# The first six input projections of each mixer as three products of rounded halves

## The diff under test

The first six input chunks of each mixer are computed as `hi*xhi + lo*xhi + hi*xlo`. For each of them the order of chunks has a second place of the ring (`take_both`), into which ScalarE writes the rounded weights (`win_high`); VectorE writes the low half over the weights themselves (`win_low`). The tokens are split ahead of the mixer as they are ahead of a feed-forward step, and are also kept whole for the later chunks. The first chunk is multiplied in three passes, by what is ready. The high halves of the first two chunks stand on ScalarE ahead of the norm's squares, and their low halves on VectorE ahead of the residual sums; the others stand between the tokens, the row work and the convolutions. The l2 sums stay where they are in TensorE's order.

```diff
@@ -46,6 +46,7 @@
 FFN_ORDER = [c for p in range(FT // 2 + 1) for c in
              ((("w13", 2 * p), ("w13", 2 * p + 1)) if p < FT // 2 else ()) + ((("w2", p - 1),) if p else ())]
 AFTER_MS = {"p8.0": 0, "p8.1": 1, "p9.0": 2, "p9.1": 3}
+SPLIT_WIN = [12, 0, 1, 2, 3, 4]
 MOD_AT = {13 + i: (i // 2, i % 2) for i in range(16)}
 ROW_A, ROW_B, ROW_I, ROW_F = 0, 32, 64, 96
 
@@ -486,14 +487,48 @@
                 def half(o, h):
                     return o[64 * (h % 2):64 * (h % 2) + 64, :]
 
-                def project(o, w, ch, t, first=False):
+                def project(o, w, ch, t):
                     for k in range(KT):
-                        if first:
-                            eng.wait_ge(*step_of("xmt", m, k))
                         if ch < 13:
                             mm(o, w[:, k, P * t:P * t + P], xa[:, k, XS], k == 0, k == KT - 1)
                         else:
                             mm(o, xa[:, k, T + P * t:T + P * t + P], w[:, k, 0:o.shape[1]], k == 0, k == KT - 1)
+
+                def project_halves(o, both, ch, t):
+
+                    (hi, lo), at_t = both, slice(P * t, P * t + P)
+                    for k in range(KT):
+                        if ch < 13:
+                            mm(o, hi[:, k, at_t], xhi[:, k, :], k == 0, False)
+                            mm(o, lo[:, k, at_t], xhi[:, k, :], False, False)
+                            mm(o, hi[:, k, at_t], xlo[:, k, :], False, k == KT - 1)
+                        else:
+                            mm(o, xhi[:, k, at_t], hi[:, k, :], k == 0, False)
+                            mm(o, xhi[:, k, at_t], lo[:, k, :], False, False)
+                            mm(o, xlo[:, k, at_t], hi[:, k, :], False, k == KT - 1)
+
+                def project_first(both):
+
+                    hi, lo = both
+                    for k in range(KT):
+                        eng.wait_ge(*step_of("xh", m, k))
+                        for t in range(2):
+                            mm(bank(1, 256 * t, 256 * t + 256), hi[:, k, P * t:P * t + P], xhi[:, k, :], k == 0 and t == 0, False, free=True)
+                    eng.wait_ge(vector_done, step("wlow", m, 0))
+                    for k in range(KT):
+                        for t in range(2):
+                            mm(bank(1, 256 * t, 256 * t + 256), lo[:, k, P * t:P * t + P], xhi[:, k, :], False, False, free=True)
+                    for k in range(KT):
+                        eng.wait_ge(vector_done, step("xl", m, k))
+                        for t in range(2):
+                            mm(bank(1, 256 * t, 256 * t + 256), hi[:, k, P * t:P * t + P], xlo[:, k, :], False, k == KT - 1, free=True)
+
+                def weight_halves(i, ch):
+
+                    no = take_both("win", l, ch)
+                    if i:
+                        eng.wait_ge(vector_done, step("wlow", m, i))
+                    return tiles(low[:, (no + 1) % RING, :], 256), tiles(low[:, no % RING, :], 256)
 
                 def weights(i, ch):
                     w = tiles(take("win", l, ch), 256)
@@ -513,8 +548,8 @@
                     if kind == "p":
                         ch, t = [int(x) for x in what.split(".")]
                         if t == 0:
-                            held_w[:] = [weights(6 + WIN_LATER.index(ch), ch), held[0]]
-                        project(beside(s, 256 if ch < 15 else 128), held_w[0], ch, t)
+                            held_w[:] = [(weight_halves if ch in SPLIT_WIN else weights)(6 + WIN_LATER.index(ch), ch), held[0]]
+                        (project_halves if ch in SPLIT_WIN else project)(beside(s, 256 if ch < 15 else 128), held_w[0], ch, t)
                         if t:
                             held[0] = held_w[1]
                             release()
@@ -583,9 +618,12 @@
                     at["n"] += n
 
                 for i, ch in enumerate(WIN_FIRST):
-                    w = weights(i, ch)
-                    for t in range(2):
-                        project(bank(1 + i, 256 * t, 256 * t + 256), w, ch, t, i + t == 0)
+                    both = weight_halves(i, ch)
+                    if i == 0:
+                        project_first(both)
+                    else:
+                        for t in range(2):
+                            project_halves(bank(1 + i, 256 * t, 256 * t + 256), both, ch, t)
                     release()
                     found["proj", m, i] = found["chunk", held[0]]
                     if i == 4:
@@ -1376,8 +1414,6 @@
                 for t in kts:
                     act(o[:, t], i[:, t], ACT.Identity, *(key if t == kts[-1] else ()),
                         scale=scale[:, t:t + 1], bias=bias[:, t:t + 1]).then_inc(scalar_done, 1)
-                    if key and key[0] in ("xm_a0", "xm_a1", "xm_a2", "xm_a"):
-                        found["xmt", key[1], t] = (scalar_done.name, done.count)
 
             def whole(m, c):
 
@@ -1390,6 +1426,13 @@
                     eng.wait_ge(tensor_done, step("oa" if c < 3 else "acc", m - 1))
                 eng.wait_ge(landed[n % RING], loads(n))
                 act(whi(m, c), tiles(ring[:, n % RING, :], 256), ACT.Copy, "whole", m, c).then_inc(scalar_done, 1)
+
+            def win_high(m, i):
+
+                n = found["chunk_no", "win", m // 3, SPLIT_WIN[i]][1]
+                eng.wait_ge(landed[n % RING], loads(n))
+                eng.wait_ge(*step_of("chunk", n + 1 - RING))
+                act(low[:, (n + 1) % RING, :], ring[:, n % RING, :], ACT.Copy, "wround", m, i).then_inc(scalar_done, 1)
 
             def highs(m, i, scale, bias, kts):
 
@@ -1444,6 +1487,9 @@
                 if to_ffn:
                     whole(m + 1, 0)
                     whole(m + 1, 1)
+                elif m < 5:
+                    win_high(m + 1, 0)
+                    win_high(m + 1, 1)
                 for q in range(4):
                     eng.wait_ge(vector_done, step("cen", m, q))
                     act(ff_sq[:, 512 * q:512 * q + 512], ff_cen[:, 512 * q:512 * q + 512], ACT.Square, "sq", m, q).then_inc(scalar_done, 1)
@@ -1456,18 +1502,16 @@
                     context(1)
                     return
                 co = aux[:, (m + 1) % 2, :]
-                if to_ffn:
-                    for t in range(4):
-                        eng.wait_ge(vector_done, step("xn0", m, t) if t < 2 else step("xn", m, 1))
-                        highs(m + 1, tiles(ff_cen, 256), co[:, 16:24], co[:, 24:32], range(t, t + 1))
-                    eng.wait_ge(vector_done, step("xn", m, 3))
-                    tokens(m + 1, tiles(ff_cen, 256), co[:, 16:24], co[:, 24:32])
-                    for c in range(2, 4):
+                for t in range(4):
+                    eng.wait_ge(vector_done, step("xn0", m, t) if t < 2 else step("xn", m, 1))
+                    highs(m + 1, tiles(ff_cen, 256), co[:, 16:24], co[:, 24:32], range(t, t + 1))
+                eng.wait_ge(vector_done, step("xn", m, 3))
+                tokens(m + 1, tiles(ff_cen, 256), co[:, 16:24], co[:, 24:32])
+                for c in range(2, 4):
+                    if to_ffn:
                         whole(m + 1, c)
-                else:
-                    for t in range(4):
-                        eng.wait_ge(vector_done, step("xn0", m, t) if t < 2 else step("xn", m, 1))
-                        affine(m, xa[:, :, XS], tiles(ff_cen, 256), co[:, 16:24], co[:, 24:32], range(t, t + 1), ("xm_a0", "xm_a1", "xm_a2", "xm_a")[t], m + 1)
+                    else:
+                        win_high(m + 1, c)
                 g0_, b0_ = COLS["ln_g"][0] + 8 * m, COLS["ln_b"][0] + 8 * m
                 affine(m, res[:, :, XS], tiles(ff_cen, 256), cols[:, g0_:g0_ + 8], cols[:, b0_:b0_ + 8], range(0, 4))
                 eng.wait_ge(vector_done, step("xn", m, 3))
@@ -1577,8 +1621,11 @@
                 act(rcoef[:, 0:1], col("row_log", l), ACT.Exp, "rco", m).then_inc(scalar_done, 1)
                 eng.wait_ge(scalar_done, done.count)
                 act(r_ln, r_ln, ACT.Ln, "rln", m, bias=1.0).then_inc(scalar_done, 1)
+                win_high(m, 4)
                 for t in range(6):
                     silu(t)
+                    if t == 1:
+                        win_high(m, 5)
                 eng.wait_ge(scalar_done, done.count)
                 act(g_sq, W(QKV, 1536), ACT.Square, "l2sq", m).then_inc(scalar_done, 1)
                 one_table()
@@ -1990,8 +2037,12 @@
                 eng.wait_ge(vector_done, done.count)
                 for t in kts:
                     ts(o[:, t], i[:, t], scale[:, t:t + 1], MUL, bias[:, t:t + 1], ADD, *(key if t == kts[-1] else ())).then_inc(vector_done, 1)
-                    if key:
-                        found["xmt", key[1], t] = (vector_done.name, done.count)
+
+            def win_low(m, i):
+
+                n = found["chunk_no", "win", m // 3, SPLIT_WIN[i]][1]
+                eng.wait_ge(scalar_done, step("wround", m, i))
```

(12 more changed lines are left out.)

## What the kernel has to compute

```python
def layer(x):                                  # twice
    x = layer_norm(ALPHA * x + 0.5 * (1 + g0) * swiglu(modulate(x, ...), w13, w2), ...)
    x = layer_norm(ALPHA * x + (1 + g1) * token_mixer(modulate(x, ...), w_in, w_out, ...), ...)
    x = layer_norm(ALPHA * x + 0.5 * (1 + g2) * swiglu(modulate(x, ...), w13, w2), ...)

def token_mixer(h, w_in, ...):
    p = h @ w_in                               # split into the inputs of three mixers
    qkv = causal_conv_silu(p_gdn, conv)        # 4 taps, per column
    q, k = l2norm(q), l2norm(k)                # then the gated delta rule, and two attentions
```

## The kernel as it stood

| what | value |
|---|---|
| median of 3 runs (lowest to highest) | 1824.52 us (1821.23 to 1829.62) |
| the profiled execution: its time, its span | 1824.79 us, 1823.0 us |
| busy TensorE, VectorE, ScalarE | 1739.7 us (95%), 1238.7 us (68%), 706.6 us (39%) |
| granted TensorE clock, mean | 0.99 |
| DMA, bytes moved and mean rate | 326.58 MB, 179 GB/s |
| start to start of two convolved tiles on VectorE, second mixer | 2.07 us |

### Profiler output for the unedited kernel

The page is one execution under the profiler, slowest core; times in us unless marked ns, Lnnn a source line. Parts: engine busy times, 40 slices in busy tenths (PEclk is TensorE's granted clock), DMA queues, the critical chain, the costliest instruction groups (busy, mean ns, idle before and its releaser), DMA issues. The chain is left out here.

```text
span 1823.0 us, 29529 instructions
## 1 busy us (share of the span) xinstructions
PE 1739.7 (95%) x12600; PEld 1505.6 (83%) x12600; DVE 1238.7 (68%) x1896; ACT 706.6 (39%) x945; POOL 0.2 (0%) x4
## 2 busy tenths in 40 slices
PE   2999999999999999999999999999989999999998
PEld 2999988878999989998888789999834556747898
DVE  6877754855877777675657558987795778426744
ACT  2433243323643363334342254342421345224344
POOL 0000000000000000000000000000000000000000
PEclk9999999999999999999999999999999999999999
DMA  9877732342577738674325336775274000221102
GB/s 391 348 280 276 277 116 93 140 185 113 206 290 278 306 126 298 234 276 186 139 71 198 128 140 255 299 262 223 105 292 157 1 28 19 108 112 47 47 24 93
DMA packets 47650, 326.58 MB, mean 179 GB/s; under 512 B 5024, under 2 KB 8224, under 8 KB 8480
## 3 DMA queue, kind: packets, MB, share of 16 engines
q1 hardware_dynamic: 47520, 324.69, 46.8%
HBM read 323.62 MB, written 1.05 MB: 178 GB/s over the span
## 5 line engine op out<-in xcount | busy, mean ns | idle before, releaser
L329 PE MATMUL ps<-xa,ring 128*128 128x256 f32 (+1 forms) x1568 | 401.9, 415 | 14.4 <-ACT xa L1360 6.2
L329 PE MATMUL ps<-xhi,low 128*128 128x256 f32 x1536 | 407.3, 281 | 0.0
L329 PEld LDWEIGHTS ps<-xa,ring 128*128 128x128 f32 x1568 | 299.2, 193 | 110.6 <-issue 67.0
L329 PE MATMUL ps<-xhi,whi_wk 128*128 128x256 f32 x1072 | 297.6, 289 | 39.6 <-ACT xhi L1360 38.8
L1360 ACT ACTIVATE wk<-ps 128x256 f32<-128x256 f32 (+4 forms) x221 | 109.6, 503 | 495.8 <-PE ps L329 426.6
L329 PE MATMUL ps<-xlo,whi_wk 128*128 128x256 f32 x1072 | 290.6, 280 | 0.0
L329 PEld LDWEIGHTS ps<-xhi,low 128*128 128x128 f32 x1536 | 280.7, 189 | 0.2
L1360 ACT ACTIVATE whi_wk<-ring 128x2048 fp32r<-128x2048 f32 x100 | 191.5, 1918 | 162.9 <-DMA ring<-in_stream_dram 95.8
L329 PEld LDWEIGHTS ps<-xhi,whi_wk 128*128 128x128 f32 x1072 | 204.0, 195 | 41.2 <-issue 40.9
L1924 DVE TENSOR_TENSOR low<-ring,whi_wk 128x2048 fp32r<-128x2048 f32 (+1 forms) x101 | 228.5, 2264 | 6.6 <-ACT whi_wk L1360 6.6
L329 PE MATMUL ps<-wk 64*64 64x64 f32 (+10 forms) x2712 | 210.3, 262 | 5.8 <-ACT wk L1360 4.3
(11 more groups left out here) (124 smaller groups left out, 2337.6 us busy)
## 6 DMA issues: line engine op xcount, KB each, us to landing
ring<-in_stream_dram SPq DMA_DIRECT2D x302, 1024.0 KB, 5.4
ring<-in_cond_dram SPq DMA_DIRECT2D x2, 1024.0 KB, 5.5
tab<-in_tab_dram SPq DMA_DIRECT2D x1, 1440.0 KB, 20.7
res<-in_xt_dram SPq DMA_DIRECT2D x1, 1024.0 KB, 17.5
res<-in_ct_dram SPq DMA_DIRECT2D x1, 1024.0 KB, 10.8
out_dram<-wk SPq DMA_DIRECT2D x4, 256.0 KB, 2.5
cond<-in_cond_dram SPq DMA_DIRECT2D x1, 512.0 KB, 4.4
tab<-in_wg_dram SPq DMA_DIRECT2D x1, 512.0 KB, 5.7
```

Source lines behind the costliest of these rows:

```text
L329: last[0] = nc.tensor.matmul(o, l, r, start=start, stop=stop, skip_group_check=free)
```

## A guess before measuring

VectorE was to become the limit, 6.4 us a chunk against TensorE's 5.7. Of at most 15 us gain, only the sixth chunk's 0.9 us a mixer, 1.8 us in both, would remain: 1822.5 us, range 1815 to 1829.

## Measured

Run time stayed within half a per cent, up by 0.25%.

| kernel | median, us | ratio to before, 95% interval |
|---|---|---|
| before | 1825.28 | 1 |
| changed | 1830.82 | 1.0025 [1.0018, 1.0032] |

The change makes the kernel 0.25% slower by the ratio; the medians are 5.5 us apart. One of the 20 executions of the changed kernel took 2203.73 us at a mean granted clock of 0.75; it counts in the median, but not in the ratio. The page of the changed kernel shows the counts that moved: fp32r products in place of f32 ones (192 more records of TensorE), with VectorE 1273.6 us busy instead of 1238.7, and one slice of the span with a lower granted clock of TensorE, which the page before did not have (the line PEclk has one digit a slice).

A forecast was written before the change was run, and what follows sets the result against it.

The forecast's parts named there:

- The step that failed: TensorE, each mixer: four chunks' gain ends in the wait for the squares; the sixth keeps 1.25 less 0.35, about 0.9 us.
- The wait itself: TensorE after its fifth chunk in program order: waits for the normalisation's squares, about 6 us long.
- TensorE's price of a chunk: Mixer input chunks: 48 products at 0.12 us take about 5.7 us; a first chunk waiting for tokens' halves, 7.6 us.
- VectorE as the limit: Mixer chunks: low half 2.28 us plus convolution 4.1 us makes 6.4 us on VectorE against TensorE's 5.7.
- Two low halves ahead of the mixer: VectorE ahead of the mixer: two low halves push the residual sums back by about 0.7 us.
- The time of the squares: VectorE reaches the normalisation's squares at 887.0 us, after 20.5 us of work from about 866.5; before, 886.7.
- The way to the other side: ScalarE's roundings and low halves late one more chunk: wait grows 5 us a mixer, 1834 us; slower by over 0.5%, 0.07.

## Review

### Why the prediction was wrong

The prediction was a gain of 1.8 us; measured was a loss of 0.25% by the ratio, about 4.6 us, and 5.5 us between the medians.

- **Main cause.** The l2 sums are the sums of squares of the first convolved tiles, and TensorE waits for the squares. VectorE, which makes the low halves between its convolutions, lets the squares come hardly earlier than before (0.20 us in the first mixer), so TensorE, faster at its chunks, now stands for 5.16 us in the first mixer and 4.89 us in the second. Behind that wait its granted clock falls to the lower level, and l2 takes 5.46 and 4.31 us instead of 2.75. With the wait filled by unneeded products the clock stayed at 1.00 there in both mixers, and the kernel took 1824.64 us, 0.9995 [0.9985, 1.0004] of the kernel before, against 1.0025 with the wait idle. From the start of l2 to the broadcast products that end this stretch, some 16 us behind it, the two mixers then took 4.4 us less. With l2 put behind the sixth chunk, so that there is work in place of the wait, the kernel took 1816.23 us.
- **The step that failed** is the last one of the sum: four chunks' gain ends in the wait, and the sixth chunk, behind it, keeps its own, about 0.9 us a mixer. The wait itself was forecast, at about 6 us, but counted only as gain lost; the clock behind it was put at nothing, without a reason. The two l2 sums alone lose (5.46 - 2.75) + (4.31 - 2.75) = 4.3 us, against 1.8 us of gain. With the clock kept up by the filled wait, 1824.64 us stood against 1825.90 us for the kernel before in the same rounds, which the forecast gain of 1.8 us fits. The trace of the kernel before already showed the effect: from 60 us on, TensorE has eight waits of 2.19 to 4.79 us, and behind each of them the clock was granted at the lower level for a time; one is the wait at the mixer's start, with 0.95 from 230 to 266 us.
- **TensorE's price of a chunk** was right: 5.7 us forecast, 5.65 measured; the first chunk took 8.0 us where 7.6 was forecast.
- **VectorE as the limit** was right: 6.4 us a chunk forecast and measured. Two low halves ahead of the mixer cost the norm 0.69 us (sums at 223.97 us instead of 223.28), where 0.7 was forecast. With one low half moved behind a convolution, l2 started 2.21 us earlier, which shows that these low halves have a part in its time.
- **The time of the squares** was nearly right: forecast 0.3 us later than before; l2 started 0.20 us earlier in the first mixer.
- **The way to the other side** was named wrongly: roundings and low halves that come late for one more chunk, with 5 us more of wait a mixer (put at 1834 us, though 10 us on top of 1822.5 are 1832.5). The roundings and low halves were in time for every chunk of TensorE. ScalarE did hold VectorE up once, by 3.64 us at the first chunk's sigmoid, and the forecast had counted such a delay.
- **What stays open.** The profiled execution of the changed kernel is 7.3 us behind. Of these, 3.2 us lie in a second stretch at the lower clock (0.58 from 1020 to 1028 us). The stretch ahead of it was 99% busy, as in the kernel before, which kept 1.00 there. It did not show in the profiled executions of the three kernels with l2 moved, the wait filled, or one low half later. Whether the wait ahead of l2 brings it about, or only the moment at which these instructions come, was not tried. It need not be in every execution: 19 of the 20 times of the changed kernel go from 1827.83 us, at a mean granted clock of 0.988, to 1833.38 us, at 0.984, and the profiled one took 1832.03 us. The kernel before spreads likewise, from 1822.67 us at 0.991 to 1830.55 us at 0.987. Another 1.4 us come from the two feed-forward steps between the mixers, where the lower clock behind a wait of 2.20 us falls on later products, which take 0.89 and 0.54 us longer; why it falls there is not shown. The last 1.2 us, behind the second mixer, come in steps of at most 0.4 us and were not followed.

The Trainium skill, "TensorE: Matmul & The Clock Gate", section "What's actually happening", says that the throttled clock is the default and that activity releases it. The trace agrees at l2: 0.52 of the clock behind 0.84 us of work in 6 us, and 1.00 with the same place filled. It does not agree in the second stretch, 0.58 behind 9.91 us of work in 10 us.

### What to carry to other kernels

Making an engine faster ahead of a wait that it does not set turned the gain into idle time here, and on TensorE that idle time was not free: look at the granted clock of the stretch behind the wait, and add the slower instructions to the sum. The price can be read in the trace from before, behind the waits that are there already. Work that is independent of the wait belongs in front of it in program order: moving one block of l2 sums behind the next chunk turned 0.25% slower into 0.53% faster, with not one instruction removed.

### What the runs showed of the hardware

- Waits of 4.89 and 5.16 us on TensorE were followed by the lower clock, and so were waits of only 2.13 and 2.89 us (l2 at 4.41 and 4.16 us). A wait of 0.35 or 0.49 us was not (2.83 us each).
- In the five profiled executions, from 60 us on, 42 of 44 waits of 2.1 to 5.2 us were followed by the lower clock within 5 us, and no wait of 0.9 to 1.6 us was. The two exceptions are a wait of 2.11 us at the start of the first mixer with l2 moved (1.00 in the 5 us from 232.40 us on) and one of 2.20 us ahead of a feed-forward step with the wait filled (1.00 in the 5 us from 456.47 us on).
- The clock also fell once, for some 7 us, behind a stretch in which TensorE was busy for 9.91 of 10 us, mostly with products smaller than 128x128 by 128x256. Being shown as busy did not keep the clock up there.
